# A hybrid mixer and routed-expert layer on one core: paired value products, earlier turned rows, reordered low parts, a refilled first piece

## Chip, cores and metric

One core of a Trainium2 chip runs the whole layer as one program. The metric is the device time of one execution in microseconds; the number given for a kernel is the median of its runs.

## What is computed

One residual layer on x of 512 tokens by 1024 features, all float32. Three token mixers share one input projection; then a two-level routed mixture of 16 experts (width 512, one group of four, two experts of it for each token).

```
h = rms_norm(x, norm_mix);  proj = h @ w_in                      # (512,1024) @ (1024, 7456)
o_a = forgetting_attention(fq, fk, fv, ff + fox_f_bias, ...)     # 8 heads of 64, causal, softmax
o_b = rms_norm(gla_chunked(gq, gk, gv, log_a)) * silu(gr)
o_c = mamba2_branch(sz, sxbc, sdt, ...)
x = x + sum_b(sigmoid(gate_b) * (o_b' @ w_branch[b])) @ w_out
t = rms_norm(x, norm_ffn)
combine = weights of the 2 chosen experts of the chosen group
x = x + sum_e combine[:, e] * ((silu(t @ w_gate[e]) * (t @ w_up[e])) @ w_down[e])
```

## The kernel before

Every large product runs as three passes of TensorE in a reduced float32 format. An operand is split into a high part (ScalarE, `split_hi`, a copy into the format) and a low part (VectorE, `split_lo`, the operand less its high part); `passes` issues high by high, low by high and high by low. A weight unit is 512 by 512 numbers (1 MB). Units come from memory by SyncE's queue into staging buffers and from there through a ring of three split buffers (`RING`); the semaphores `hi_ready`, `lo_ready` and `unit_used` count the units that ScalarE, VectorE and TensorE have done. `PE`, `DVE`, `ACT` and `POOL` name TensorE, VectorE, ScalarE and GpSimd.

**Projections and attention.** The order of the work up to the gates is a list, `SCHED`, built by `schedule`; each engine walks through the same list and does its share of each entry. A piece is six products: two of four blocks of 128 input features, three passes each, for one bank s. Piece (block 0, unit 0, s 0, q 0) is special: its first half unit is split ahead of the rest (`hi0_done`, `lo0_done`), and it does the high passes of two blocks of features, waits, and does their low passes. Attention takes 16 steps (four head pairs by four blocks of 128 queries). In step n the list has: `turn` n (transposes of the probabilities into bank 6; ScalarE copies them to `probT[n % 2]` once the value product of step n - 2 is done), `score` n + 2 (three passes, the decay term and a causal mask added by products of an identity with `maskq`, into banks 4 and 5), `pv` n - 1 (value product of the step before, into bank 7), three or four pieces, and for the steps with n % 4 of 2 or 3 a second `turn`. Scores work on half the array's rows (64) and all columns, for two heads side by side; the mask and the value products work on all rows and half the columns (64).

**Expert stage.** Tokens are placed into 23 slots of 128 rows (16 items for the experts, 7 for an overflow). Items 0 and 1 get their rows by products with a permutation (`permute` into banks 0 to 3, high parts by ScalarE, low parts by VectorE's `perm_lo`); at that time VectorE also does the routing arithmetic, in a chain. The rows of items 2 to 15 are gathered from memory by GpSimd (`gather`), turned by eight transposes into banks 4 and 5 (`turn_rows`) and split by `x_hi` (ScalarE) and `x_lo` (VectorE). An item n on TensorE: gate product (two units, bank 0) with `turn_hid` (four transposes of the last item's hidden rows) between its two units, down product of item n - 1 (two units, banks 2 and 3), `turn_rows` of item n + 1, up product (two units, bank 1). Items 3 to 14 run in a hardware loop of two items. On ScalarE an item is: split unit +2, `hid_hi`, +3, `silu`, +4, +5, `rows_out` twice, `x_hi`, +6, +7; on VectorE: +2, `hid_lo`, +3, +4, +5, `x_lo`, +6, +7, `gated`.

Lines that matter: `schedule` L78; first piece L2173; score's mask L2246; value products L2263; routing and `perm_lo` L1918 to L1942; first expert units `first_unit` L2559; `item` on ScalarE L1394, on VectorE L2009, on TensorE L2635; start of the item sequence on VectorE L2021. The first low halves are at L1507, splits at L739 and L761 (halves L752).

## Time and profile before

| | |
|---|---|
| three runs | 854.46, 855.65, 855.92 us (median 855.65) |
| profiled execution | 854.89 us, span 853.1 us |
| TensorE busy | 832.0 us of the span, 98% |
| VectorE, ScalarE, GpSimd busy | 68%, 57%, 11% |
| mean granted TensorE clock | 0.995 of full |

The page gives the busy time of each engine, the span in 40 slices, the queues of the transfers and the costliest groups of instructions. A row of the timeline is: start (us from the span's start), length, engine, line, operation, output from inputs, active rows by columns of the array for products, the shape of the moving operand, count, and in brackets idle time before it with what ended it. Rows of several instructions (x4) run from the first start to the last end; products are pipelined, so what counts is the distance from start to start.

### The profile page before, as it was taken

Reading aid. Unit: us, or ns where it says so; the run is one execution under the profiler, and the core shown is the slowest. Engines: PE = TensorE matmul, PEld = TensorE weight load, DVE = VectorE, ACT = ScalarE, POOL = GpSimd, SP = SyncE. Lnnn points to the kernel's source line nnn. Section 1 sums busy time; section 2 is a strip of 40 time slices with the busy share of each in tenths; the row PEclk is TensorE's granted clock in tenths of the full one; section 3 lists DMA queues with packets and bytes.
Section 4 is the critical chain, followed back from the end, with each engine's and each line's share of the span. In section 5 each row is a group of like instructions: output and inputs, shape, how many; then the busy total and the mean of one; then the engine's idle time right before and its main releaser. Section 6 shows DMA issues by size and latency. Waiting matters only on the chain.

```text
span 853.1 us, 11672 instructions
## 1 busy us (share of the span) xinstructions
PE 832.0 (98%) x4252; PEld 675.3 (79%) x4252; DVE 580.6 (68%) x689; ACT 484.4 (57%) x583; POOL 95.3 (11%) x130
## 2 busy tenths in 40 slices
PE   5999999999999999999999999999999999999995
PEld 4777777777877778888888888877888888888884
DVE  5657546766745787424434455799989989899893
ACT  6466445554456342421231423587888788887882
POOL 5510000000000110000000000303121111211002
PEclk9999999999999999999999999999999999999998
DMA  6432013313113013333233582699999999999942
GB/s 217 151 99 74 25 51 100 99 50 100 50 50 99 1 50 128 119 98 99 99 99 139 179 322 105 224 401 391 354 376 371 372 375 369 365 359 346 375 173 28
DMA packets 60174, 159.56 MB, mean 187 GB/s; under 512 B 10673, under 2 KB 11786, under 8 KB 60130
## 3 DMA queue, kind: packets, MB, share of 16 engines
q1 hardware_dynamic: 51504, 145.89, 46.9%
q0 software_dynamic: 4464, 7.95, 3.9%
q10 hardware_dynamic: 4162, 5.13, 1.7%
q8 instruction: 28, 0.46, 0.2%
q14 instruction: 16, 0.13, 0.0%
HBM read 154.16 MB, written 12.58 MB: 195 GB/s over the span
## 4 chain that ended last, share of the span: by engine, by line
PE 95%; ACT 1%; DVE 1%; DMA 1%; issue 0%; ACTq 0%; POOL 0%; POOLq 0%; DVEq 0%
PE bank L2097 27%; PE bank L2099 26%; PE bank L2098 26%; PE bank L2625 1%; PE bank L2240 1%; PE bank L2275 1%; PE bank L2260 1%; PE bank L2382 1%; PE bank L2226 1%; PE bank L2468 1%; PE bank L2632 1%; DMA rows<-in_fox_k_norm 1%; ACT whi L739 0%; DVE hTl L1495 0%; PE bank L2249 0%; PE bank L2500 0%
## 5 line engine op out<-in xcount | busy, mean ns | idle before, releaser
L761 DVE TENSOR_TENSOR wlo<-mstage,whi 128x2048 fp32r<-128x2048 f32 x91 | 206.8, 2290 | 26.8 <-ACT whi L739 26.7
L739 ACT ACTIVATE whi<-mstage 128x2048 fp32r<-128x2048 f32 x96 | 183.7, 1918 | 22.1 <-PE bank L2099 19.9
L2097 PE MATMUL bank<-hTh,whi 128*128 128x512 f32 x366 | 148.3, 405 | 0.7 <-DVE wlo L1507 0.7
L761 DVE TENSOR_TENSOR wlo<-stage,whi 128x2048 fp32r<-128x2048 f32 (+1 forms) x39 | 87.3, 2242 | 90.4 <-ACT whi L739 89.7
L2099 PE MATMUL bank<-hTh,wlo 128*128 128x512 f32 x366 | 142.9, 390 | 0.0
L2098 PE MATMUL bank<-hTl,whi 128*128 128x512 f32 x366 | 142.6, 390 | 0.0
L739 ACT ACTIVATE whi<-stage 128x2048 fp32r<-128x2048 f32 (+1 forms) x39 | 73.0, 1873 | 78.9 <-PE bank L2099 70.6
L2097 PE MATMUL bank<-whi,xTh 128*128 128x512 f32 (+1 forms) x256 | 101.4, 396 | 1.0 <-issue 0.9
L2099 PE MATMUL bank<-whi,xTl 128*128 128x512 f32 (+1 forms) x256 | 98.4, 384 | 0.0
L2098 PE MATMUL bank<-wlo,xTh 128*128 128x512 f32 (+1 forms) x256 | 98.1, 383 | 0.0
L2097 PEld LDWEIGHTS bank<-hTh,whi 128*128 128x128 f32 x366 | 68.7, 188 | 19.0 <-issue 4.3
L2098 PEld LDWEIGHTS bank<-hTl,whi 128*128 128x128 f32 x366 | 68.8, 188 | 14.8 <-issue 1.4
L2099 PEld LDWEIGHTS bank<-hTh,wlo 128*128 128x128 f32 x366 | 68.7, 188 | 14.7
L2097 PEld LDWEIGHTS bank<-whi,xTh 128*128 128x128 f32 x256 | 48.2, 188 | 12.2 <-DVE wlo L761 2.2
L2099 PEld LDWEIGHTS bank<-whi,xTl 128*128 128x128 f32 x256 | 48.1, 188 | 9.9
L2098 PEld LDWEIGHTS bank<-wlo,xTh 128*128 128x128 f32 x256 | 48.3, 189 | 8.1
L1006 POOL DMA_INDIRECT out_dram<-yrow,tabid x15 | 24.3, 1617 | 211.0 <-ACT yrow L1391 203.6
L2097 PE MATMUL bank<-whi,hdh 128*128 128x512 f32 x120 | 46.9, 391 | 0.0
L2099 PE MATMUL bank<-whi,hdl 128*128 128x512 f32 x120 | 46.8, 390 | 0.0
L2098 PE MATMUL bank<-wlo,hdh 128*128 128x512 f32 x120 | 46.8, 390 | 0.0
L2097 PE MATMUL bank<-whi,hTh 128*128 128x512 f32 x96 | 40.8, 425 | 0.0
L2099 PE MATMUL bank<-whi,hTl 128*128 128x512 f32 x96 | 37.6, 391 | 0.0
(416 smaller groups left out, 1383.9 us busy)
## 6 DMA issues: line engine op xcount, KB each, us to landing
mstage<-in_w_exp_gate SPq DMA_DIRECT2D x32, 1024.0 KB, 14.4
mstage<-in_w_exp_up SPq DMA_DIRECT2D x32, 1024.0 KB, 16.8
mstage<-in_w_exp_down SPq DMA_DIRECT2D x32, 1024.0 KB, 17.8
stage<-in_w_in SPq DMA_DIRECT2D x28, 1024.0 KB, 5.1
stage<-in_w_branch SPq DMA_DIRECT2D x6, 1024.0 KB, 5.0
stage<-in_w_out SPq DMA_DIRECT2D x4, 1024.0 KB, 5.1
xin<-in_x SPq DMA_DIRECT2D x4, 512.0 KB, 5.5
x<-in_x SPq DMA_DIRECT2D x4, 512.0 KB, 7.2
```

What stands on the lines that cost most here:

```text
L739: nc.scalar.activation(whi_of(u)[:, :, 0:n], source_of(u)[:, :, 0:n], ACT.Copy).then_inc(hi_ready, 1)
L761: nc.vector.tensor_tensor(wlo_of(u)[:, :, 0:n], source_of(u)[:, :, 0:n], whi_of(u)[:, :, 0:n].bitcast(F32), ALU.subtract).then_inc(lo_read ...
L1006: g.indirect_dma_start(acc, bass.IndirectOffsetOnAxis(tabid[:, i:i + 1], 0), yrow[:, par, :], None, bounds_check=T - 1, oob_is_err=False, ...
L2097: t.matmul(out, lhs[0], rhs[0], start=start, stop=False)
L2098: t.matmul(out, lhs[0], rhs[1], start=False, stop=False)
L2099: return t.matmul(out, lhs[1], rhs[0], start=False, stop=stop)
L2226: t.matmul(whole(b), blk64[:, :], qsq[:, m % 2, :], start=True, stop=True).then_inc(full[b], 1)
L2240: t.matmul(bank[4 + hh][:, 0:w], a[r, pr, i * P:(i + 1) * P], b[r, pr, 0:w], start=first, stop=False)
L2260: ins = t.transpose(bank[6][:, q * w + k * P:q * w + (k + 1) * P], prob[:, n % 2, hh, k * P:(k + 1) * P], ident[:, :])
L2275: ins = t.matmul(bank[7][hh * 64:hh * 64 + 64, i * P:(i + 1) * P], fv[:, k, h * 64:h * 64 + 64], probT[:, n % 2, hh, k * P:(k + 1) * P], s ...
L2382: ins = t.matmul(bank[4][:, h * 64:h * 64 + 64], dec[:, h, :], xdt[:, h * 64:h * 64 + 64], start=True, stop=True)
L2468: ins = t.matmul(bank[6][:, 32 * i:32 * i + 20], h2T[:, k, :], wr[:, k, :], start=first and q == 0, stop=last and q == 3)
```

## The change

Five edits. (1) `schedule` puts the value products of two steps together, in every even step from 2 on (steps n - 2 and n - 1) and after the last step (14 and 15). (2) The causal mask of a score is added by one product over all 128 columns for each head, instead of two over 64 columns, for scores below 4 and odd ones; the other scores keep the old form. (3) `turn_rows` of item n + 1 moves from behind the down product to behind `turn_hid`, between the two gate units; `x_hi` moves ahead of `silu`, `x_lo` ahead of the split of unit +4. (4) On VectorE the low parts of the permuted rows (`perm_lo`) move ahead in the routing arithmetic, and `x_lo(2, 0)` ahead of the whole split of unit 11 (it stood between its halves). (5) The first piece does the high passes of all four blocks of features, with a wait for the second half of the high part, then the low passes of two; the next piece does only the low passes of the other two.

```diff
@@ schedule
-        if n:
-            out.append(("pv", n - 1))
+        if n and n % 2 == 0:
+            out += [("pv", n - 2), ("pv", n - 1)]
...
-    out.append(("pv", steps - 1))
+    out += [("pv", steps - 2), ("pv", steps - 1)]
@@ ScalarE, item
                 split_hi(act, u + 3, m)
+                if n < NEXP - 1:
+                    x_hi(n + 1, (n + 1) % 2, m)
                 silu(n, m)
...
                 rows_out(n - 1, 1, (n - 1) % 2, m)
-                if n < NEXP - 1:
-                    x_hi(n + 1, (n + 1) % 2, m)
                 split_hi(act, u + 6, m)
@@ VectorE, routing
             split_lo_half(dve, U_MOE + 2, 0)
+            perm_lo(0)
+            perm_lo(1)
             total = pl[:, 64:80]
...
-            perm_lo(0)
-            perm_lo(1)
+            perm_lo(2)
             dve.wait_ge(a12_done, 1)
...
-            perm_lo(2)
             perm_lo(3)
@@ VectorE, item
                 split_lo(dve, u + 3, m)
+                if n < NEXP - 1:
+                    x_lo(n + 1, (n + 1) % 2, m)
                 split_lo(dve, u + 4, m)
                 split_lo(dve, u + 5, m)
                 if n < NEXP - 1:
-                    x_lo(n + 1, (n + 1) % 2, m)
                     split_lo(dve, u + 6, m)
@@ VectorE, ahead of item 2
             gated(1)
-            split_lo_half(dve, u + 11, 0)
             x_lo(2, 0)
-            split_lo_half(dve, u + 11, 1)
+            split_lo(dve, u + 11)
@@ TensorE, piece
                         pe.wait_ge(hi0_done, 1)
-                        for j in range(2):
+                        for j in range(4):
+                            if j == 2:
+                                pe.wait_ge(hi_ready, 1)
                             t.matmul(whole(0), whi[:, 0, j, c], hTh[:, j, :], start=j == 0, stop=False)
                             t.matmul(whole(0), whi[:, 0, j, c], hTl[:, j, :], start=False, stop=False)
                         pe.wait_ge(lo0_done, 1)
...
-                    if s == 0 and q == (u == 0):
+                    if u == 0 and s == 0:
+                        pe.wait_ge(lo_ready, 1)
+                        for j in (2, 3):
+                            t.matmul(whole(0), wlo[:, 0, j, 0:P], hTh[:, j, :], start=False, stop=False)
+                        continue
+                    if s == 0 and q == 0:
                         pe.wait_ge(lo_ready, u + 1)
@@ TensorE, score
+                    if n < 4 or n % 2:
+                        for hh in range(2):
+                            t.matmul(bank[4 + hh][:, i * P:(i + 1) * P], identb[:, :], maskq[:, :], start=False, stop=True,
+                                     skip_group_check=True).then_inc(full[4 + hh], 1)
+                        continue
@@ TensorE, item
-                up_product(n, u, 0, n % 2, m, between=lambda: turn_hid(n - 1, m))
+                def turns():
+                    turn_hid(n - 1, m)
+                    if n < NEXP - 1:
+                        turn_rows(n + 1, (n + 1) % 2, landed, m)
+
+                up_product(n, u, 0, n % 2, m, between=turns)
                 down_product(n - 1, u + 2, m)
                 if n < NEXP - 1:
-                    turn_rows(n + 1, (n + 1) % 2, landed, m)
                     up_product(n, u + 4, 1, n % 2, m)
```

## Rows read from the trace of the kernel before

**Rows 1.** The page: busy time of TensorE, and DMA engines' busy tenths in 40 slices.
```profile
PE 832.0 (98%) x4252; PEld 675.3 (79%) x4252; DVE 580.6 (68%) x689; ACT 484.4 (57%) x583; POOL 95.3 (11%) x130
...
DMA  6432013313113013333233582699999999999942
```
**Rows 2.** Timeline, first piece: VectorE's low halves, then TensorE.
```profile
17.45 2.78 DVE L1507 TENSOR_TENSOR wlo<-stage,whi 128x1024 fp32r<-128x1024 f32 x2
...
18.96 0.62 PE L2182 MATMUL bank<-hTh,wlo 128*128 128x512 f32 x2
20.28 0.50 PE L2097 MATMUL bank<-hTh,whi 128*128 128x512 f32 x1 [0.70 <-DVE wlo L1507]
20.61 0.39 PE L2098 MATMUL bank<-hTl,whi 128*128 128x512 f32 x1
```
**Rows 3.** Timeline, TensorE: a mask followed by full products.
```profile
89.06 0.30 PE L2249 MATMUL bank<-maskq,identb 128*64 128x128 bf16 x4
89.29 0.50 PE L2097 MATMUL bank<-whi,hTh 128*128 128x512 f32 x1
89.62 0.40 PE L2098 MATMUL bank<-wlo,hTh 128*128 128x512 f32 x1
```
**Rows 4.** Timeline, TensorE: a mask followed by value products.
```profile
134.71 0.30 PE L2249 MATMUL bank<-maskq,identb 128*64 128x128 bf16 x4
134.84 0.39 PE L2275 MATMUL bank<-probT,fv 128*64 128x128 f32 x4
```
**Rows 5.** Timeline, TensorE: a full-wide bf16 product (16 columns) and what follows.
```profile
515.29 0.18 PE L2478 MATMUL bank<-ab,trib 128*128 128x16 bf16 x1
515.33 0.48 PE L2097 MATMUL bank<-whi,yTh 128*128 128x512 f32 x1
515.64 0.39 PE L2098 MATMUL bank<-wlo,yTh 128*128 128x512 f32 x1
```
**Rows 6.** Timeline, entry of the expert stage: TensorE, and VectorE's sixth split.
```profile
556.48 0.47 PE L2570 MATMUL bank<-whi,xTh 128*128 128x512 f32 x1 [0.82 <-ACT xTh L1356]
...
568.33 2.28 DVE L761 TENSOR_TENSOR wlo<-mstage,whi 128x2048 fp32r<-128x2048 f32 x1
...
570.76 0.47 PE L2097 MATMUL bank<-whi,xTh 128*128 128x512 f32 x1
...
577.09 0.39 PE L2099 MATMUL bank<-whi,xTl 128*128 128x512 f32 x1
577.60 0.50 PE L2097 MATMUL bank<-whi,xTh 128*128 128x512 f32 x1
```
**Rows 7.** Timeline, rows of item 2: ScalarE, VectorE, TensorE.
```profile
586.00 1.09 ACT L1367 ACTIVATE xTh<-bank 128x512 fp32r<-128x512 f32 x2 [0.50 <-PE bank L2625]
...
587.22 1.28 DVE L2001 TENSOR_TENSOR xTl<-bank,xTh 128x512 fp32r<-128x512 f32 x2
...
588.00 0.47 PE L2097 MATMUL bank<-whi,xTh 128*128 128x512 f32 x1 [0.90 <-issue]
```
**Rows 8.** Timeline, TensorE in the loop: turned hidden rows, and turned gathered rows.
```profile
626.24 0.60 PE L2632 MATMUL bank<-ident,hid 128*128 128x128 f32 x4
626.59 0.47 PE L2097 MATMUL bank<-whi,xTh 128*128 128x512 f32 x1
...
652.74 1.04 PE L2625 MATMUL bank<-ident,xg 128*128 128x128 f32 x8
```
**Rows 9.** Stretches: length, busy PE, PEld, DVE, ACT, POOL, clock, DMA, GB/s.
```profile
640.00:653.00 13.00, 13.00 (x62) 10.52 (x61) 12.07 (x8) 10.00 (x9) 0.00 (x0) 1.00 1.02 367
652.70:653.60 0.90, 0.90 (x10) 0.86 (x8) 0.90 (x1) 0.90 (x3) 0.00 (x0) 1.00 0.95 391
```
**Rows 10.** Timeline, GpSimd: gather of item 3's rows.
```profile
579.04 2.17 POOL L998 DMA_INDIRECT xg<-h2rows,tabid  x1 [0.30 <-issue]
```
**Rows 11.** The tile of gathered rows: issue to landing.
```profile
DMA to landing us min/median/max: 8.7/9.8/11.3
```
**Rows 12.** Timeline, VectorE in the loop: an item's fourth split.
```profile
647.16 2.29 DVE L761 TENSOR_TENSOR wlo<-mstage,whi 128x2048 fp32r<-128x2048 f32 x1 [0.45 <-ACT whi L739]
```

## The prediction

> **What bounds the kernel now.** I read the page first. TensorE is busy for 832.0 of 853.1 us [rows 1], so a term counts only if it takes work, a restart or idle time from TensorE; work moved on another engine counts only where TensorE waits for it. Then I went through TensorE's timeline for places where two starts lie further apart than the spacing of a stream. A full product (512 columns) starts 0.23 us after the one before it: two in a row take 0.62, one alone 0.39 [rows 2]. Four kinds of place stand out: the first projection piece, where TensorE stood idle 0.70 us for a low part [rows 2]; the attention steps, where a change of the array's tiling costs a drain and a late restart [rows 3, 4]; the entry of the expert stage, with three waits for VectorE [rows 6, 7]; and the expert loop, which has no visible wait (13.00 of 13.00 us busy) although VectorE is busy 12.07 of 13.00 there [rows 9].
>
> **A. First piece.** Before, the piece does four high products, waits for the first low half, does two, then waits for the second. The second of the two starts at 18.96 + 0.23 = 19.19, the next product could start at 19.42 and starts at 20.28: 0.86 us lost, and its follower comes 0.33 instead of 0.23 later, 0.10 more [rows 2]. The change puts four further high products (0.92 us) into that hole. Their operands are there: VectorE's second low half, which reads the second high half, has long begun, and the activations of these four blocks were multiplied just before. TensorE then arrives at 20.33, the low half is done at 17.45 + 2.78 = 20.23 [rows 2]. Gain 0.96; if it arrives a shade early, 0.86. Nothing next is late: the transfers and splits of the second and third weight units are used a full unit (over 10 us) later.
>
> **B. Attention.** A score ends with four half-wide mask products. Alone, they take 89.29 - 89.06 = 0.23 us and the full product after them is followed after 0.33 [rows 3]; ahead of value products, which have the same tiling, the mask takes 0.13 [rows 4]. So leaving the half-wide tiling costs 0.10 for the drain and another 0.10 for the restart. The change lets ten of sixteen scores (0 to 3 and the odd ones from 5) end with two full-wide mask products, none of them followed by value products; the value products go in pairs behind the half-wide masks of the other six, and twice where there is no score. Each of the ten drops mask and restart of 0.23 + 0.33 = 0.56 and gets two full-wide masks and a restart. The way in, from the half-high score products, is a change of tiling both before and after. No row has a full-wide 128-column mask. From below: the narrow 16-column one takes 0.04 and its follower's gap is 0.31 [rows 5], so two give 0.39 and a gain of 0.17. From above: they cost 0.23 and restart like the half-wide ones, gain nothing; I see no reason for a loss, since products and columns do not grow. I take 0.13 for the two masks, as for the four half-wide ones where no drain follows (the same columns pass through the array), and 0.31: gain 0.56 - 0.44 = 0.12 each, 1.2 for ten. The last step has no score: its value products move to the pair at the end, and one entry and one exit go, about 0.3 (three times 0.10). Sum 1.5, between 0.2 and 2.0. For a load-and-multiply pair of 128 columns the Trainium skill (TensorE: Matmul & The Clock Gate, Back-to-back issue gap) gives a sustained 81 ns; by it the two masks take 0.16, an estimate, and this part gives 1.2 rather than 1.5.
>
> What the pairing adds is a wait: ScalarE's copy of a turned block in an even step waits for the value products of two steps ago, now queued behind that step's score, so it starts some 1 to 2 us later. Behind it on ScalarE stand the evictions, exponentials and splits of that step. Scores are made two steps (some 14 us) ahead of their use and splits a unit ahead, and TensorE shows no gap there now; I cost it at 0. If that cover were gone, TensorE's second turn of a step, which needs bank 6, would wait up to 1 us in each of the four even steps with two turns.
>
> **C. Expert rows.** At the entry TensorE's first product waits for the first low part of the gathered rows and starts at 556.48 [rows 6]. With the two low parts ahead of VectorE's routing arithmetic, it could start about 0.9 us earlier. But VectorE runs without a break from there to 570.6 and its order changes, not its sum: the low part of the sixth weight unit ends at 568.33 + 2.28 = 570.61 either way, and TensorE takes that unit at 570.76, right behind it [rows 6]. So the 0.9 us is lost again on the way. What is left is indirect: ScalarE, released by TensorE a little earlier, splits the eighth unit earlier, and TensorE, whose first product on it starts 0.51 after the one before instead of 0.23 (577.09 to 577.60, [rows 6]) and restarts with another 0.10, gains up to 0.38. I take 0.3, between 0 and 0.7.
>
> **D. Low parts of item 2's rows.** TensorE starts item 2 at 588.00 after 0.90 us of idle time: it waits for VectorE's first half, which starts at 587.22 behind half a weight split, although ScalarE's high half was done at 586.60 [rows 7]. With the split behind it, the half starts at 586.65, takes 0.68, and TensorE starts 0.10 later at 587.43: gain 0.57. The split that is moved back ends near 587.9 + 2.3 = 590.2; its unit is needed one unit and the transposes later, near 591.4.
>
> **E. The loop.** Blocks of four and of eight transposes last 0.60 and 1.04, so 0.11 for each further one; the product behind a block of four starts after 0.35, 0.09 less than four times that, since the last hands over early [rows 8]. A late restart (0.31 as in [rows 5], against 0.23) just gives this back. So one block instead of two saves about 0.01 to 0.02 per item, 0.2 us in 13 items. The gathered rows are now turned 8 us earlier. Gathers have margin in the loop: issued 1.5 items before their use, landed in at most 11.3 us [rows 11]. In item 2 the margin is least: issued at 579.04 [rows 10], landed by 590.3 at worst, used behind one unit and four transposes at 587.4 + 2.7 + 0.35 = 590.5. In VectorE's queue two subtractions (1.28 us, [rows 7]) go ahead of an item's split of unit +4. Walked through from [rows 12]: the split of unit +3 runs from 647.16 to 649.45, the two subtractions to 650.7, the split of unit +4, whose high part I estimate ready at about 650.8 behind the moved copies, to 653.1; TensorE wants that unit right behind the down product, which ends near 653.6 with the turned rows (0.87) now ahead of it. That leaves about 0.5 us to spare. The split of unit +6, on which the next item's start hangs, loses nothing, since the row copies no longer stand before its high part. I take no change from waits, 0.2 for this part, between -0.3 and 0.6.
>
> **Sum.** 0.96 + 1.5 + 0.3 + 0.57 + 0.2 = 3.5 us. The profiled execution took 854.89 us (853.1 span, 1.8 around it), so 851.4 for it; it lay 0.76 under the median of 855.65. From the median: **852.1**. With all terms at their ends, gains lie between 1.3 and 4.8 (854.3 to 850.8), and the runs of one kernel spread over 1.5 us.
>
> **Rivals.** (1) The full-wide masks drain like the half-wide ones. Against it: the narrow full-wide product restarts in 0.31 [rows 5]. Then B is 0.3, the sum 2.3, 853.3. (2) The early gains are swallowed: TensorE meets, somewhere before the expert stage, a chain that does not move with it. For it: VectorE's unbroken chain in C is just that for the part next to it. Against: the transfers of that stage are short and nothing but the start waits. Only D, E and part of C stay: 1.0, 854.6, no change that can be told. (3) Weights from memory become the bound of the loop: the DMA engines are busy in nine tenths or more over the expert stage, but drop to four and two tenths in the last two slices [rows 1], so the transfers end before the products do and about 1 us gained inside the stage fits; if not, C to E go: 853.2. (4) Slower: VectorE's split of unit +4 in each item becomes the bound. It has 0.5 us left; each further us costs 13 us. It decides from where the chain high copy, two subtractions, split takes over 0.75 us longer than in the rows (0.25 in each of 13 items eats the 3.3 us of the other parts); at 1 us longer: about 859. For it: VectorE's 12.07 of 13.00 [rows 9]; against it: the rows' durations repeat within some tens of ns. (5) Twelve transposes in a row lower TensorE's clock. The eight in a row ran at a granted clock of 1.00, 2.4 GHz, as did the products around them [rows 9]. If the twelve products behind each block ran at 1.2 GHz, they would cost 12 x 0.23 = 2.7 us more in 13 items, 36 us: 888. The Trainium skill (TensorE: Matmul & The Clock Gate, Part 4: PE-mode transpose) says that transposes do not count as busy time for the clock gate; the trace of blocks of eight does not show it.
>
> **How the numbers follow.** A difference of 0.2%, 1.7 us, is about what a measurement of this kernel can tell from none. Forecast 0.68; rival 1 0.13; rival 2 0.10; rival 3 0.04; rival 4 0.04; rival 5 0.01. Faster: forecast, 1 and 3, 0.85; same: rival 2, 0.10; slower: 4 and 5, 0.05. The range takes in the forecast's better end with half a us of spread, rivals 1 and 3, and leaves out the worst corner and rivals 2, 4 and 5: 850.3 to 853.9.
>
> **What would show it.** After: the first piece without idle time ahead of its last products; a value-free score followed by a full product within 0.45 of its masks' start; value products in two adjacent groups in even steps only; TensorE's first expert product near the last permuting product, yet the sixth unit's product still right behind its low part; item 2's first product about 0.5 us after the end of the down product instead of 1.3; turned rows directly behind the turned hidden block, and an item period of 17.8 us or a little less. Wrong if that period grows, if ScalarE's late copies open gaps in even attention steps, or if the first turn in item 2 waits for its gather.

## The result, and the profile after

The changed kernel takes 849.44 us (median of four runs, 849.26 to 849.64) beside 855.56 us for the kernel before on the same chip (four runs, 854.46 to 855.92): a ratio of 0.9937, 95% interval 0.9925 to 0.9949. The profiled execution took 849.48 us, its span 847.7 beside 853.1 us. The prediction was 852.1, between 850.3 and 853.9: the direction was right, the gain was larger than the range allowed for. The page of the changed kernel, its line of TensorE and its slices of the DMA engines, which answer to [rows 1]:

```profile
PE 829.3 (98%) x4232; PEld 677.0 (80%) x4232; DVE 580.0 (68%) x688; ACT 485.3 (57%) x583; POOL 108.2 (13%) x130
...
DMA  6422012313113014333323492699999999999962
```

VectorE and ScalarE do what they did, but for a fraction of a us, and the shares are those of before. Where the time went is seen by following the same instruction through both traces. For each stretch I take the median, over its products on TensorE, of the start after less the start before, and then the difference between two neighbouring stretches. (The first products start up to 0.45 us apart from profile to profile, before any edit acts; the differences take that out. In stretches where a run has no edit the same difference still comes out up to 0.11 us from nothing, so a tenth in the table is near its limit.) The last column is from the four kernels with one part of the change each, further down.

| part, and the stretches compared | forecast, bounds | in the changed kernel | alone |
|---|---|---|---|
| A first piece, 13 to 14.5 and 75 to 87 us | 0.96, 0.86 to 0.96 | 0.86 | 0.88 |
| B attention, 75 to 87 and 230 to 500 us | 1.5, 0.2 to 2.0 | 2.01 | 2.01 |
| C permuted rows, 540 to 546 and 582 to 587 us | 0.3, 0 to 0.7 | 0.56 | 0.56 |
| D item 2's rows, 582 to 587 us and the first products of item 2 (588 to 590.5) | 0.57 | 0.56 | 0.56 |
| E loop, from there (alone: from 582 to 587 us) to 826 to 829 us | 0.2, -0.3 to 0.6 | 1.06 | 1.03 |
| sum | 3.5 | 5.05 | 5.04 |

By the last product the changed kernel is 4.9 us earlier (the 5.05 less 0.1 by which its first products lay later), and the spans differ by 5.3. The stretch from the start of TensorE's last product to the end, in which the last rows are added in memory, took 10.66 us before and 10.24 after; that is the rest. In the profiles of this study that keep the order of the output copies at the end it lies between 9.8 and 10.7, whatever was changed, so I put these 0.4 us to the spread of the profiles. The rest of the 6.1 us between the medians lies in the kernel before, whose profiled execution was 0.7 us faster than the median of its four runs. In three of the sets of runs below (20 to 32 runs each) its median was 854.8 to 855.1. Beside these the changed kernel would have gained 5.3 to 5.7 us; whether the higher median here is chance or belongs to the chip is not known.

The timeline of the changed kernel, first piece, a mask, the entry of the expert stage, and item 2 (columns as in front):

```profile
19.99 0.61 PE L2184 MATMUL bank<-hTh,wlo 128*128 128x512 f32 x2
20.45 0.67 PE L2189 MATMUL bank<-hTh,wlo 128*128 128x512 f32 x2
20.95 0.39 PE L2097 MATMUL bank<-hTh,whi 128*128 128x512 f32 x1
...
88.30 0.28 PE L2255 MATMUL bank<-maskq,identb 128*128 128x128 bf16 x2
88.40 0.48 PE L2097 MATMUL bank<-whi,hTh 128*128 128x512 f32 x1
88.71 0.40 PE L2098 MATMUL bank<-wlo,hTh 128*128 128x512 f32 x1
...
552.55 0.58 PE L2582 MATMUL bank<-whi,xTh 128*128 128x512 f32 x1
...
565.31 2.28 DVE L761 TENSOR_TENSOR wlo<-mstage,whi 128x2048 fp32r<-128x2048 f32 x1
...
567.74 0.47 PE L2097 MATMUL bank<-whi,xTh 128*128 128x512 f32 x1
...
574.32 0.44 PE L2097 MATMUL bank<-whi,xTh 128*128 128x512 f32 x1
574.60 0.40 PE L2098 MATMUL bank<-wlo,xTh 128*128 128x512 f32 x1
...
583.30 1.29 DVE L2001 TENSOR_TENSOR xTl<-bank,xTh 128x512 fp32r<-128x512 f32 x2 [0.49 <-ACT xTh L1367]
...
583.37 0.40 PE L2099 MATMUL bank<-whi,hdl 128*128 128x512 f32 x1
584.09 0.47 PE L2097 MATMUL bank<-whi,xTh 128*128 128x512 f32 x1 [0.32 <-issue]
```

First piece: no idle time is left ahead of the low products, where [rows 2] have 0.70; the second of the late pair starts 0.28 behind the first (20.45 + 0.67 - 0.39 = 20.73) and not 0.23. Mask: two full-wide masks and the late restart take 0.10 + 0.31 = 0.41, where the four half-wide ones took 0.23 + 0.33 in [rows 3]. Entry: the first product comes 3.93 us earlier than in [rows 6], of which 2.77 were won before; by the sixth unit 0.25 of that 1.17 are left (567.74 beside 570.76, right behind its low part, 565.31 + 2.28 = 567.59, as in [rows 6]), and by the eighth, 0.56: its first product stood 0.51 behind the one ahead of it in [rows 6] and now stops TensorE hardly at all (574.32, 0.23 behind the one at 574.09, and the next one 0.28 later). Item 2: the low parts start 0.63 after the high ones instead of 1.22, and TensorE waits 0.32 instead of 0.90 ([rows 7]).

The loop, an item of the changed kernel: chain from the down product to the next item's start (ScalarE's first output copy is released by the down product's end).

```profile
645.34 1.28 DVE L2001 TENSOR_TENSOR xTl<-bank,xTh 128x512 fp32r<-128x512 f32 x2
646.75 4.53 DVE L761 TENSOR_TENSOR wlo<-mstage,whi 128x2048 fp32r<-128x2048 f32 x2
...
649.16 0.20 ACT L1389 ACTIVATE pad<-epsc 128x1 f32<-128x1 f32 x1 [0.20 <-PE bank L2099]
...
649.56 0.39 PE L2097 MATMUL bank<-whi,xTh 128*128 128x512 f32 x1
...
650.53 3.86 ACT L739 ACTIVATE whi<-mstage 128x2048 fp32r<-128x2048 f32 x2
652.48 4.49 DVE L761 TENSOR_TENSOR wlo<-mstage,whi 128x2048 fp32r<-128x2048 f32 x2 [1.20 <-ACT whi L739]
654.82 0.19 PEld L2097 LDWEIGHTS bank<-whi,xTh 128*128 128x128 f32 x1
655.00 0.39 PE L2097 MATMUL bank<-whi,xTh 128*128 128x512 f32 x1
655.23 0.39 PE L2098 MATMUL bank<-wlo,xTh 128*128 128x512 f32 x1
...
657.72 0.60 PE L2644 MATMUL bank<-ident,hid 128*128 128x128 f32 x4
658.16 1.04 PE L2637 MATMUL bank<-ident,xg 128*128 128x128 f32 x8
```

The same chain in the kernel before, one item:

```profile
652.33 0.20 ACT L1389 ACTIVATE pad<-epsc 128x1 f32<-128x1 f32 x1 [0.20 <-PE bank L2099]
...
653.70 1.08 ACT L1367 ACTIVATE xTh<-bank 128x512 fp32r<-128x512 f32 x2
654.65 3.81 ACT L739 ACTIVATE whi<-mstage 128x2048 fp32r<-128x2048 f32 x2
656.62 4.51 DVE L761 TENSOR_TENSOR wlo<-mstage,whi 128x2048 fp32r<-128x2048 f32 x2 [0.97 <-ACT whi L739]
658.99 0.19 PEld L2097 LDWEIGHTS bank<-whi,xTh 128*128 128x128 f32 x1 [0.18 <-DVE wlo L761]
659.07 0.42 PE L2097 MATMUL bank<-whi,xTh 128*128 128x512 f32 x1
659.32 0.39 PE L2098 MATMUL bank<-wlo,xTh 128*128 128x512 f32 x1
```

In both, TensorE's item starts right behind the low part of unit +6 (before: 656.62 + 2.3 = 658.9, start 659.07; after: 654.77, start 655.00). From the down product's end (the first ScalarE row) to that start it is 6.74 us before and 5.84 after: TensorE lost the 0.87 us of turned rows in that stretch, and ScalarE lost the 0.95 of their high copies, so the chain gained only 0.09 us on TensorE: from the end of that low part to the item's first product it was 0.14 us in the kernel before and is 0.23 in the changed one. That is enough to end a wait that TensorE's products show no idle time for. What waits is the load of the product's weights (PEld), which is held for the low part: it starts 0.08 ahead of its product before (658.99, 659.07) and 0.18 after (654.82, 655.00). The first product itself is not late (0.23 behind the one ahead of it in both); its follower is.

I took the distances between all consecutive starts of an item, mean over ten or eleven items: an item fell from 17.792 to 17.702 us, 90 ns. (In the kernels below that keep the old loop an item takes 17.776 to 17.789 us, so up to 16 of these are spread.) Of the 90, about 23 are the item's first product (followed after 253 ns before, 230 after), 21 to 26, by the items taken, are the first turned hidden block, which waited for VectorE's gated product (131 to 136 ns to the next, and 109 after), 10 are the entry and exit of the second block of transposes, and some 30 lie in products that follow each other 2 to 5 ns faster, about half of them behind the second block. Both waits stand in the list of what the weight loads waited for (600 to 830 us; us in total, times, longest; idle times over 0.15 us only), before:

```profile
PEld bank L2097 <- DVE wlo L761: 1.6, 9, 0.2
PEld bank L2632 <- DVE hid L1947: 1.4, 7, 0.2
```

and after, where the first has left the list:

```profile
PEld bank L2644 <- DVE hid L1947: 0.3, 2, 0.2
```

These are idle times of the loads, not what TensorE lost; that is what the distances between starts give.

### The profile page after: what moved, and what is told of

Its sections match the earlier page's. It is cut to its first block, busy times and chain, and to the rows that moved or that the text cites. A ratio compares the mean times of both kernels' runs of the same rounds, so it can differ in the third digit from the quotient of the medians.

```text
span 847.7 us, 11631 instructions
## 1 busy us (share of the span) xinstructions
PE 829.3 (98%) x4232; PEld 677.0 (80%) x4232; DVE 580.0 (68%) x688; ACT 485.3 (57%) x583; POOL 108.2 (13%) x130
## 4 chain that ended last, share of the span: by engine, by line
PE 96%; DVE 2%; DMA 0%; issue 0%; POOL 0%; ACT 0%; POOLq 0%; DVEq 0%
PE bank L2097 27%; PE bank L2099 26%; PE bank L2098 26%; PE bank L2637 1%; PE bank L2247 1%; PE bank L2287 1%; PE bank L2272 1%; PE bank L2394 1%; PE bank L2233 1%; PE bank L2480 1%; PE bank L2644 1%; PE bank L2122 1%; PE bank L2339 0%; DVE wlo L752 0%; PE bank L2469 0%; PE bank L2357 0%
```

## The experiments

**One part at a time.** Four kernels are the one before with one part of the change each.

First piece (part 5 of the change):

```diff
-                        for j in range(2):
+                        for j in range(4):
+                            if j == 2:
+                                pe.wait_ge(hi_ready, 1)
...
+                    if u == 0 and s == 0:
+                        pe.wait_ge(lo_ready, 1)
+                        for j in (2, 3):
+                            t.matmul(whole(0), wlo[:, 0, j, 0:P], hTh[:, j, :], start=False, stop=False)
+                        continue
```

> The kernel before with the first piece's edit alone (four high products put in the place of the wait for the low half). If the step was sized well and nothing later swallows it, TensorE's products from the second piece on stand about 0.8 to 0.95 us earlier than before, and the whole span is shorter by the same, 0.9 us. If the gain is swallowed at the entry of the expert stage (VectorE's chain there does not move), the shift shrinks to about 0 before the expert loop and the time equals that of before.

Measured: 853.66 us beside 854.76 (ratio 0.9988, 0.9979 to 0.9997). TensorE is 0.88 earlier behind the first piece and still 0.89 at its last product. Nothing swallows it, so the second rival falls for this part.

Attention (parts 1 and 2):

```diff
-        if n:
-            out.append(("pv", n - 1))
+        if n and n % 2 == 0:
+            out += [("pv", n - 2), ("pv", n - 1)]
...
+                    if n < 4 or n % 2:
+                        for hh in range(2):
+                            t.matmul(bank[4 + hh][:, i * P:(i + 1) * P], identb[:, :], maskq[:, :], start=False, stop=True,
...
```

> The kernel before with the attention's two edits alone (value products in pairs, full-wide masks on ten scores). By the prediction's sizes TensorE is 1.5 us earlier behind the last attention step (0.12 for each of ten masks, 0.3 for the last step); by the sizes seen in the trace of the changed kernel it is 2.0 us earlier (0.157 each, 0.365 for the last step, and about 0.1 more from the neighbours). If the first piece's earlier start was needed for that, it is less than 1.5. Either way the shift should last to the end of the span.

Measured: 852.80 us beside 854.76 (0.9976, 0.9967 to 0.9986); 2.01 us by the products, kept to the end (2.03). The larger size is the right one, and it needs no other part.

Entry (part 4):

```diff
             split_lo_half(dve, U_MOE + 2, 0)
+            perm_lo(0)
+            perm_lo(1)
...
-            split_lo_half(dve, u + 11, 0)
             x_lo(2, 0)
-            split_lo_half(dve, u + 11, 1)
+            split_lo(dve, u + 11)
```

> The kernel before with the entry's edits alone (low parts of the permuted rows ahead of the routing arithmetic, item 2's low parts ahead of the whole split). By the prediction the first expert product comes 0.9 to 1.2 us earlier, all but 0.3 of it is lost again by the sixth and eighth units, and item 2 gains 0.57: 0.9 us at item 2. By the trace of the changed kernel 0.6 is left of the first and 0.55 of the second: 1.15 us. A rival: what was left of the first part there came from the earlier stages being early, and alone it leaves 0.

Measured: 853.43 us beside 854.76 (0.9983, 0.9974 to 0.9993). The first expert product comes 1.17 us earlier, as in the changed kernel, 0.56 of it is left ahead of item 2, and item 2 adds 0.56: the rival, that the rest of part C came from the earlier stages, falls.

Loop (part 3):

```diff
@@ ScalarE, VectorE, item: x_hi ahead of silu, x_lo ahead of unit +4
@@ TensorE, item
+                def turns():
+                    turn_hid(n - 1, m)
+                    if n < NEXP - 1:
+                        turn_rows(n + 1, (n + 1) % 2, landed, m)
```

> The kernel before with the loop's edits alone (gathered rows turned behind the turned hidden rows between the gate halves, their high and low copies moved ahead). By the prediction the 13 items gain 0.2 us in all, from one block of transposes instead of two. By the changed kernel's trace they gain about 1.1: 0.2 to 0.25 from the merged block, 0.27 from a wait of the first transposes that is gone, about 0.55 from products that follow each other a little faster (mean 223.6 instead of 224.2 ns over some 970 gaps). If that larger gain came only because the entry's edits had left VectorE ahead, this run shows 0.2 to 0.5 and the first transposes still wait in every second item (up to 164 ns instead of 109).

Measured: 853.68 us beside 854.76 (0.9987, 0.9978 to 0.9996). The loop gains 1.03 us by the products, an item takes 17.701 us, and the first transposes wait in no item (109 ns). The larger size needs no help from the entry.

The four gains add up, 1.10 + 1.96 + 1.33 + 1.08 = 5.5 us by the medians and 5.04 by the products, to what the whole change gives by the products, 5.05. Within the tenth that a stretch is uncertain by, the parts do not act on one another; that the sums agree to 0.01 is luck.

**Attention taken apart.** First the pairs alone, then the full-wide masks alone.

```diff
-        if n:
-            out.append(("pv", n - 1))
+        if n and n % 2 == 0:
+            out += [("pv", n - 2), ("pv", n - 1)]
...
-    out.append(("pv", steps - 1))
+    out += [("pv", steps - 2), ("pv", steps - 1)]
```

> The kernel before with the value products in pairs, all masks in their old half-wide form. Counting changes of the array's tiling: odd steps end in a half-wide mask and leave it (as scores without value products did), even steps have mask, two steps' value products and one exit; the number of changes is that of before, but for the last step, whose value products share one entry and one exit with the step before it: 0.37 us in all by the trace of the changed kernel. If each value product that stands behind another one also saves something, up to 0.1 each, it is up to 1.1. If ScalarE's later copies of the probabilities open gaps, it is negative.

Measured: 854.68 us beside 855.11 (0.9999, 0.9989 to 1.0008); 0.31 us earlier by the products, and no gap opens in an even step. That is about the last step's share, a little less than expected; the times alone can't tell it from none.

```diff
+                    if n < 4 or n % 2:
+                        for hh in range(2):
+                            t.matmul(bank[4 + hh][:, i * P:(i + 1) * P], identb[:, :], maskq[:, :], start=False, stop=True,
...
```

> The kernel before with full-wide masks for scores 0 to 3 and the odd ones, value products still one step at a time, so that seven of the ten full-wide masks are followed by half-wide value products. The three others (scores 0 to 2) save 0.157 us each, 0.47. For the seven: if a mask saves only because no exit from the half-wide tiling follows it, they save nothing and may cost up to 0.1 each (the entry into the half-wide tiling now comes behind full-wide products): 0.47 down to -0.2. If the full-wide mask is cheaper by itself (0.095 for two against 0.13 for four half-wide ones), they save 0.035 each: 0.7.

Measured: 855.48 us beside 855.11 (1.0005, 0.9996 to 1.0015); 0.31 us later by the products. The timeline of TensorE in this kernel where value products follow:

```profile
105.84 0.28 PE L2248 MATMUL bank<-maskq,identb 128*128 128x128 bf16 x2
106.05 0.44 PE L2280 MATMUL bank<-probT,fv 128*64 128x128 f32 x4
106.42 0.50 PE L2097 MATMUL bank<-hTh,whi 128*128 128x512 f32 x1
```

Here the two masks take 0.21, not 0.10, which I read as a drain at the change to the half-wide tiling behind them, and the values take 0.37. From mask to full product it is 0.58, where a half-wide mask with values takes 0.14 + 0.32 = 0.46 at the same place before. Three masks save 0.47 and the sum is a loss of 0.31, so seven lose 0.11 each, just past the end of what was expected (0.1 each). So neither edit is worth more than 0.3 us alone, and both together are worth 2.0: beside the last step's share, the pairs make room for masks with no half-wide neighbour.

**Which half of the loop edit.** The turn alone, with both copies of the rows in their old places:

```diff
@@ TensorE, item; ScalarE and VectorE as before
+                def turns():
+                    turn_hid(n - 1, m)
+                    if n < NEXP - 1:
+                        turn_rows(n + 1, (n + 1) % 2, landed, m)
...
-                    turn_rows(n + 1, (n + 1) % 2, landed, m)
```

> The kernel before with TensorE's part of the loop edit alone: the gathered rows are turned behind the turned hidden rows, while ScalarE and VectorE copy them in their old places. In the run with the whole loop edit an item took 17.701 us instead of 17.792: 18 ns from the merged block, 43 from two waits (the item's first product, 253 to 231, and its first transpose, 130 to 109), 30 from the products behind the second block. Theory one, the waits end because the copies moved: here both stay (253 and 130) and the period is 17.74. Theory two, they end because the turn moved out of the way of the down product: both are gone here too and the period is 17.70.

Measured: 866.13 us beside 855.07 (1.0134, 1.0118 to 1.0149), neither theory. An item takes 18.652 us. The waits of TensorE in this kernel (us in total, times, longest):

```profile
PE bank L2097 <- DVE wlo L761: 8.3, 13, 0.7
```

and its timeline at an item's start:

```profile
661.52 0.39 PE L2099 MATMUL bank<-whi,xTl 128*128 128x512 f32 x1
662.57 0.50 PE L2097 MATMUL bank<-whi,xTh 128*128 128x512 f32 x1 [0.66 <-DVE wlo L761]
662.91 0.39 PE L2098 MATMUL bank<-wlo,xTh 128*128 128x512 f32 x1
```

The turned rows, 0.87 us, stood between the down product and the next item's start and covered the chain of output copies, high part and low part of unit +6. Taken away without the 0.95 us of copies in that chain, each item waits 0.82, and 0.11 more for the late product behind it. The moved copies pay for the moved turn; this is what the prediction had only in one sentence ("loses nothing, since the row copies no longer stand before its high part").

Then the copies in their new places, with the rows turned in a block of their own ahead of the down product:

```diff
@@ TensorE, item; ScalarE and VectorE as in the changed kernel
                 up_product(n, u, 0, n % 2, m, between=lambda: turn_hid(n - 1, m))
+                if n < NEXP - 1:
+                    turn_rows(n + 1, (n + 1) % 2, landed, m)
                 down_product(n - 1, u + 2, m)
                 if n < NEXP - 1:
-                    turn_rows(n + 1, (n + 1) % 2, landed, m)
```

> The kernel before with the loop edit, but the gathered rows turned in a block of their own between the second gate unit and the down product, so that TensorE again has two blocks of transposes in an item; the copies keep their new places. If the merged block is what counts (18 ns for the block itself, 30 for the products behind the second one, which follow more slowly), an item takes 17.75 us, and the two waits stay gone. If the period comes out at 17.70, the number of blocks has nothing to do with it and all is waits.

Measured: 857.15 us beside 855.07 (1.0026, 1.0016 to 1.0036); an item takes 17.931 us, longer than before. The timeline, VectorE's split of unit +4, then TensorE, end of a down product and start of the up product:

```profile
652.13 4.49 DVE L761 TENSOR_TENSOR wlo<-mstage,whi 128x2048 fp32r<-128x2048 f32 x2 [0.68 <-ACT whi L739]
...
654.19 0.39 PE L2100 MATMUL bank<-whi,hdl 128*128 128x512 f32 x1
654.48 0.50 PE L2098 MATMUL bank<-whi,xTh 128*128 128x512 f32 x1
654.82 0.40 PE L2099 MATMUL bank<-wlo,xTh 128*128 128x512 f32 x1
```

The distances are 0.29 and 0.34 instead of 0.23: the rows, turned one unit later, hold up the split of unit +4. That is the place that the fourth rival named, but VectorE is not full there: it waits 0.68 us for the high part of that unit, which stands behind ScalarE's copies of the late rows. What one block is worth by itself can't be read from this run, since another wait took the place.

**The margin of the fourth rival.**

```diff
-                    v.tensor_tensor(xTl[:, par, 4 * half:4 * half + 4, :], ...).then_inc(free[b], 1)
+                    parts = 8 if 3 < n < NEXP - 1 else 1
...
+                    for k in range(parts):
+                        ins = v.tensor_tensor(xTl[:, par, jj, c], ...)
+                    ins.then_inc(free[b], 1)
```

> The changed kernel with VectorE's two low parts of the gathered rows cut into sixteen narrow ones in the twelve items of the loop: the same numbers, but the engine needs longer for them by d, which the trace shows (I expect 0.5 to 1.0 us). The prediction gave the split of unit +4 half a us to spare; the trace of the changed kernel has its end at 649.05 and TensorE's first product on it at 649.56. If that is the margin, TensorE waits d - 0.5 in each item and twelve items cost 12 (d - 0.5): 0 at d = 0.5, 6 us at d = 1.0. If the margin is larger because the whole chain moves along, it costs nothing; if there is none, 12 d.

Measured: 854.30 us, 4.9 more than the changed kernel (4.0 at TensorE's last product, which is twelve items' 0.33); an item takes 18.031 us. The timeline, VectorE's narrow low parts and TensorE's up product:

```profile
664.06 2.19 DVE L2006 TENSOR_TENSOR xTl<-bank,xTh 128x64 fp32r<-128x64 f32 x16
666.16 4.49 DVE L761 TENSOR_TENSOR wlo<-mstage,whi 128x2048 fp32r<-128x2048 f32 x2
...
668.07 0.39 PE L2106 MATMUL bank<-whi,hdl 128*128 128x512 f32 x1
668.50 0.50 PE L2104 MATMUL bank<-whi,xTh 128*128 128x512 f32 x1
668.84 0.40 PE L2105 MATMUL bank<-wlo,xTh 128*128 128x512 f32 x1
```

From the first low part to the split it is 2.10 instead of 1.41 us (645.34 to 646.75 in the changed kernel), so d is 0.69. TensorE's product comes 0.43 - 0.23 = 0.20 late, which makes the margin 0.49: the prediction's half a us. The price of running out of it is higher than it said: the product behind the late one is late by another 0.11.

**Is the start of an item still just in time?** The changed kernel with ScalarE's high part of unit +6 first:

```diff
+                split_hi(act, u + 6, m)
                 rows_out(n - 1, 0, (n - 1) % 2, m)
                 rows_out(n - 1, 1, (n - 1) % 2, m)
-                split_hi(act, u + 6, m)
                 split_hi(act, u + 7, m)
```

> The changed kernel with ScalarE's high part of unit +6 ahead of the two output copies in each item, so that the split on which the next item's start hangs starts some 1.2 us earlier on both engines. In the changed kernel that split's low part ends about 0.2 us ahead of TensorE's first product on it, and the first dozen products of an item start 227 to 232 ns apart instead of 226.5, some 30 ns in all. If they are slow because the unit is just in time, they go to 226.5 and the period falls from 17.702 to 17.67 us, the span by 0.4. If they are slow for another reason (the item's several waits at its start), nothing changes: 17.70. A third way: the output copies, 1.9 us later, hold up the next item's down product or the scatter and the time grows; about 10 us lie between, so I expect no such thing.

Measured: 851.86 us beside 855.07 (0.9967, 0.9954 to 0.9979), so 2.4 us behind the changed kernel. All products at an item's start now follow after 226.6 ns in the mean: they had been slow because the unit came just in time. But an item takes 17.86 us, since unit +7, now behind both copies, ends later on VectorE, and the gated product and the transposes behind it too: from the last product to the first transpose it is 369 ns in the mean instead of 230, and to the next one 163 instead of 109. Then one copy between the two high parts:

```diff
+                split_hi(act, u + 6, m)
                 rows_out(n - 1, 0, (n - 1) % 2, m)
+                split_hi(act, u + 7, m)
                 rows_out(n - 1, 1, (n - 1) % 2, m)
-                split_hi(act, u + 6, m)
-                split_hi(act, u + 7, m)
```

> The changed kernel with ScalarE's order in an item: high part of unit +6, first output copy, high part of unit +7, second output copy. With unit +6 first and unit +7 behind both copies the item's start lost its slow products (226.5 instead of 227 to 232 ns) but the last split of the item came 1.4 us later on VectorE, and the gated product behind it and the first transpose with it: 17.865 us per item instead of 17.702. Here unit +7 can start when TensorE has used unit +4, at the same point as in the changed kernel, since the one output copy (0.6 us) fits into the pause before it. If that explanation holds, the first transpose no longer waits (109 ns) and the item's start stays fast: 17.67 us per item, 0.4 us less in all than the changed kernel. If instead the item's start being early is what delays the transposes, the period stays near 17.86.

Measured: 851.07 us beside 855.11 (0.9953, 0.9940 to 0.9967). The item is shorter, 17.685 us, its start fast and its first transposes without a long wait (113 ns), and yet the kernel is 1.6 us slower than the changed one. GpSimd's timeline in this kernel, the last scatters but one:

```profile
832.10 1.55 POOL L1006 DMA_INDIRECT out_dram<-yrow,tabid  x1 [14.71 <-ACT yrow L1391]
839.05 1.55 POOL L1025 DMA_INDIRECT out_dram<-yrow,tabh  x1 [5.40 <-ACT yrow L1391]
```

and in the changed kernel:

```profile
827.44 1.55 POOL L1006 DMA_INDIRECT out_dram<-yrow,tabid  x1 [15.04 <-ACT yrow L1391]
838.07 1.55 POOL L1025 DMA_INDIRECT out_dram<-yrow,tabh  x1 [9.07 <-ACT yrow L1391]
```

In item 15 the second output copy waits behind the last high part, its scatter is issued 4.7 us later, and the last scatter waits for that one to land. (The rows name ScalarE. Its rows were there at 837.14, the earlier scatter had landed at 838.28, where in the changed kernel it lands at 833.36.) So the same order, but item 15 as it was:

```diff
+                if n < NEXP - 1:
+                    split_hi(act, u + 6, m)
                 rows_out(n - 1, 0, (n - 1) % 2, m)
...
+                if n == NEXP - 1:
+                    split_hi(act, u + 6, m)
+                    split_hi(act, u + 7, m)
```

> The same order of ScalarE's copies (unit +6, first output copy, unit +7, second output copy), but item 15 keeps the changed kernel's order. With the new order in all items TensorE's last product came 0.1 us earlier than in the changed kernel, yet the time was 1.6 us longer: the scatter of item 14's rows was issued at 832.1 us instead of 827.4, and the last scatters, which wait for it to land, at 839.05 instead of 838.07. If that wait is the cause, the last scatters are issued about 838.0 us again, the stretch behind the last product goes back from 11.5 to the 9.8 to 10.7 us of the other profiles, and the time is that of the changed kernel less 0.1 to 0.3: 849.2. If it is not, the time stays near 851.1.

Measured: 849.85 us beside 854.93 (0.9941, 0.9927 to 0.9954). GpSimd's timeline in this kernel:

```profile
838.03 1.55 POOL L1025 DMA_INDIRECT out_dram<-yrow,tabh  x1 [9.10 <-ACT yrow L1391]
```

The last scatters are issued at 838.03 again, which bears the wait out, and 1.2 of the 1.6 us are back; an item takes 17.685 us. The 0.2 us that this makes in the loop can't be told from the changed kernel's 0.9937. No version here beats it.

## Why the prediction was wrong

The mechanisms stood where it put them, and the sum was too small: 3.5 us against 5.05 by the products. Two terms were mis-sized enough to matter.

**E, "I take no change from waits, 0.2 for this part, between -0.3 and 0.6": measured 1.06.** This is the step that failed, with its bound. The 0.01 to 0.02 per item for one block instead of two was about right (10 ns). But the loop did have waits. The prediction took "13.00 of 13.00 us busy" in [rows 9] as no visible wait; a product counts as busy for 0.39 us while the next could start after 0.23, so a wait up to 0.16 us leaves no idle time. Two such waits, some 23 ns each in the mean of an item, and products that follow more slowly, 30 ns, make about 1.0 us in 13 items. That these places hang on the splits is shown by the run with the high part of unit +6 first: there the item's start loses its slow products, and with unit +7 late the first transposes wait. For the 30 ns there is no run of its own. The distances from start to start, which the prediction used at the other places, show the first wait in the trace of before (659.07 to 659.32, above), and so does the wait of the weight loads. The prediction saw that the next item's start hangs on unit +6 and asked only if it could lose.

**B, sum 1.5, between 0.2 and 2.0: measured 2.01.** The restart was right (0.31). The two masks were taken as 0.13 and took 0.10, so each of the ten saved 0.157 instead of 0.12, 0.4 us in all. The size was taken from the four half-wide masks (0.13 in [rows 4]); the other guide, two of the narrow products of [rows 5] with 0.04 each, lay nearer. The Trainium skill (TensorE: Matmul & The Clock Gate, Back-to-back issue gap) gives a sustained 81 ns for a load-and-multiply pair of 128 columns, by which two take 0.16, an estimate; the trace has 0.10 for these two. The last step gave 0.31 alone and 0.37 in the changed kernel for 0.3. ScalarE's later copies opened no gap, as forecast.

A measured 0.86 for 0.96, the case "a shade early"; D 0.56 for 0.57; C 0.56 for 0.3, inside its bounds and nearly by the way described: at the sixth unit 0.25 is left where the prediction left nothing, and the eighth brings 0.31, as forecast.

**The range.** With every term at its best end the prediction allowed 4.8 us. E alone went 0.46 past its bound, and B came out at its own, so the sum did too. But the range had half a us of spread added, and a gain of 5.05 taken from its median of 855.65 is 850.6, inside it. What carries the measured 849.44 outside is about 1.1 us that is not in the products: the profiled execution of before lay 0.76 below that median, and the stretch behind the last product differed by 0.4. The prediction took the median of three runs as its start, and the larger sets of runs lie 0.5 to 0.9 below it.

**The rivals.** (1) Masks that drain fall with the 0.10 + 0.31, though masks with half-wide neighbours do drain, as the run with masks alone shows. (2) Gains swallowed early fall: the shift of -2.77 us stands unchanged from 230 to 546 us. (3) Weights from memory as the bound fall: the last two slices of the DMA engines are six and two tenths. (4) The split of unit +4 has the margin given, 0.49 us; it decides in two of the runs, and in one of them by way of ScalarE. (5) A lower clock does not come. The stretch of the twelve transposes in the changed kernel, and the one behind it (columns as in [rows 9]):

```profile
657.70:659.30 1.60, 1.60 (x15) 1.55 (x15) 1.60 (x1) 0.94 (x2) 0.00 (x0) 1.00 1.01 292
659.00:662.00 3.00, 3.00 (x15) 2.48 (x14) 2.58 (x3) 2.75 (x4) 0.00 (x0) 1.00 1.04 372
```

The granted clock is 1.00, 2.4 GHz, through them and behind them. The Trainium skill (TensorE: Matmul & The Clock Gate, Part 4: PE-mode transpose) says that a transpose doesn't count as TensorE being busy in the same way; these rows show no effect of it on the clock.

## What to carry to other kernels

Where an engine is reported as fully busy, look for waits in the distances between starts: a pipelined product hides a wait as long as its overlap, and such waits in a loop add up. The idle times of the weight loads name what they wait for. Work that is moved out of a stretch of one engine also takes away cover from the chain that runs beside it: move the chain's own work too, and find what comes next, as the turn alone cost 11 us and the turn with its copies won one. Two edits that give next to nothing each (a mask's width, an order of products) can be worth two us together when one makes room for the other.

## What the runs showed of the hardware

Products of 512 columns behind a block of transposes or a wait don't fall back to their spacing at once: behind the first, which is followed after 313 to 319 ns, the next nine follow after 227 to 236 (means of ten items) instead of 226.6, and behind a wait of 0.20 us the late product itself is followed after 0.34. A stop thus cost its length and 0.1 us more here. Two full-wide masks of 128 columns in bf16 stand 66 ns apart, and the full product starts 29 ns behind the second.
